# Spill-pass weights gathered straight into bf16 in a mixture-of-experts decoder layer on eight cores

**Profile.** One profiled execution on the slowest core, in us unless ns is written; L12 is line 12 of the kernel. 1 busy time (PEld: TensorE's weight loads), 2 busy tenths in 40 slices (PEclk: granted clock), 3 DMA queues, 4 the chain that ended last, 5 costly groups with the idle time before them and its releaser, 6 DMA issues.

```text
span 1729.5 us, 23466 instructions; the slowest of 8 cores (1692.3 to 1729.5 us)
## 1 busy us (share of the span) xinstructions
PE 954.0 (55%) x6681; PEld 600.4 (35%) x6681; DVE 819.3 (47%) x1545; ACT 610.9 (35%) x1046; POOL 694.3 (40%) x542
## 2 busy tenths in 40 slices
PE   0097858744946537435366651576676766667200
PEld 0043434333513213234243330454454544545100
DVE  1255645564744545333424445344454453545375
ACT  0055335213936424213233330334343343434222
POOL 1133333333343222113201113657777677674441
PEclk9999989865968666766667775778887878788555
DMA  6889899899988452792200004478878888778594
GB/s 191 232 196 223 185 198 198 157 163 183 186 159 170 76 152 92 227 315 63 65 13 19 19 19 128 152 244 258 273 257 254 275 252 276 251 253 287 178 317 167
DMA packets 127057, 316.60 MB, mean 183 GB/s; under 512 B 40010, under 2 KB 62310, under 8 KB 117716
## 3 DMA queue, kind: packets, MB, share of 16 engines
q0 software_dynamic: 57312, 109.24, 33.2%
q1 hardware_dynamic: 59780, 176.20, 29.6%
q10 hardware_dynamic: 9840, 29.65, 4.4%
HBM read 353.62 MB, written 80.30 MB: 251 GB/s over the span
## 4 chain that ended last, share of the span: by engine, by line
DMA 42%; issue 19%; PE 15%; DVE 13%; POOL 4%; ACT 4%; another core or an unknown queue 1%; DVEq 1%; ACTq 0%; SPq 0%; POOLq 0%
DMA arena<-ck,arena 21%; PE ps L1367 14%; DMA gbc<-ck,arena 10%; DMA yp<-arena 3%; DMA arena<-w_up,arena 2%; DMA arena<-w_gate,arena 2%; ACT arena L1300 1%; DVE arena L1142 1%; DVE arena L1128 1%; DVE arena L1126 1%; ACT arena L1306 1%; DVE arena L1017 1%; POOL arena L595 1%; DMA arena<-w_up 1%
## 5 line engine op out<-in xcount | busy, mean ns | idle before, releaser
L1367 PE MATMUL ps<-arena 128*128 128x512 bf16 (+5 forms) x4544 | 785.8, 335 | 351.9 <-DVE arena L1128 81.8
L1367 PEld LDWEIGHTS ps<-arena 128*128 128x128 bf16 (+2 forms) x4544 | 436.6, 121 | 644.4 <-issue 513.1
L531 POOL DMA_INDIRECT arena<-ck,arena x90 | 143.3, 1592 | 295.6 <-DMA arena<-ck,arena 273.2
L1370 PE MATMUL ps<-identb,arena 128*128 128x128 bf16 (+3 forms) x1272 | 103.9, 233 | 182.8 <-DVE arena L679 92.6
L1337 ACT ACTIVATE arena<-ps 64x512 f32<-64x512 f32 (+1 forms) x188 | 104.3, 595 | 235.8 <-DMA yrows<-arena 149.1
L1283 ACT ACTIVATE arena<-ps 128x512 bf16<-128x512 f32 (+1 forms) x320 | 145.2, 577 | 84.5 <-PE ps L1367 75.2
L1370 PEld LDWEIGHTS ps<-identb,arena 128*128 128x128 bf16 (+3 forms) x1272 | 83.0, 112 | 217.2 <-issue 203.3
L941 DVE RECIPROCAL arena<-ps 64x512 f32<-64x512 f32 x32 | 107.3, 3354 | 34.1 <-PE ps L1367 33.2
L564 POOL DMA_INDIRECT itab<-arena x34 | 33.7, 990 | 199.8 <-DVE arena L1009 168.6
L1126 DVE CAST arena<-arena 128x2048 bf16<-128x2048 f32 x30 | 38.0, 1266 | 157.7 <-DMA arena<-w_gate,arena 114.4
L1326 ACT ACTIVATE arena<-ps 128x1024 bf16<-128x1024 bf16 (+1 forms) x94 | 79.4, 886 | 70.7 <-issue 40.1
(11 more groups left out here) (226 smaller groups left out, 1207.4 us busy)
## 6 DMA issues: line engine op xcount, KB each, us to landing
arena<-w_gate SPq DMA_DIRECT2D x32, 1024.0 KB
arena<-w_up SPq DMA_DIRECT2D x32, 1024.0 KB
arena<-w_down SPq DMA_DIRECT2D x32, 1024.0 KB
arena<-xp SPq DMA_DIRECT2D x32, 512.0 KB
yrows<-arena ACTq DMA_DIRECT2D x32, 512.0 KB
yrows<-arena SPq DMA_DIRECT2D x60, 256.0 KB
arena<-w_in SPq DMA_DIRECT2D x8, 1536.0 KB, 9.9
yrows<-arena ACTq DMA_DIRECT2D x32, 256.0 KB
```

The source lines that it names most:

```text
L531: e.indirect_dma_start(compute_op=ALU.add, **piece).then_inc(s_G[h % 2], 16)
L1367: return e.matmul(out, lhsT=lhsT, rhs=rhs, start=start, stop=stop)
L1370: return e.transpose(out=out, in_=in_, identity=ident)
```

**Starting point.**

- three runs: 1732.8, 1740.22 (median), 1794.05 us
- profiled execution: 1731.06 us, span of its slowest core 1729.5 us
- busy, share of span: PE 55%, VectorE 47%, GpSimd 40%, ScalarE 35%
- 1200 to 1300 us (expert stage): PE 64.55, VectorE 48.31, ScalarE 39.19, GpSimd 72.25 us busy of 100, granted clock 0.81, DMA share 0.80
- chain that ended last: DMA 42%, issue 19%, PE 15%, VectorE 13%

**Computes.**

```python
def hier_moe(x, w_rg, b_rg, w_re, b_re, w_gate, w_up, w_down):
    ...   # group by argmax, top 2 of the 8 experts in it
    gates = jnp.sum(jax.nn.one_hot(eid, N_EXPERTS, dtype=jnp.float32) * w_top[..., None], axis=1)
    hg = jnp.einsum('td,edf->tef', x, w_gate)      # 32 x 1024 x 256
    hu = jnp.einsum('td,edf->tef', x, w_up)
    h = jax.nn.silu(hg) * hu * gates[:, :, None].astype(x.dtype)
    return jnp.einsum('tef,efd->td', h, w_down)    # 32 x 256 x 1024
```

**Modification.** The spill gathers write bfloat16 straight into the weight buffers that TensorE reads (the gather converts), so the three staging buffers, their clears and VectorE's three casts per spill pass go. TensorE waits for the gathers themselves. GpSimd, which waited for the casts before it gathered the next spill weights, now waits for the products of the previous spill pass. The freed space holds two more staging buffers for regular weights (five, was three) and a second pair of result buffers for regular passes. Small semaphores of an earlier stage are merged (left out below).

```diff
-        NWS = 3
-        wst3 = [AV(i * 8 * KiB, [128, 2048], F32) for i in range(NWS)]
+        NWS = 5
+        wst3 = [AV(o_ * KiB, [128, 2048], F32) for o_ in (0, 8, 16, 152, 160)]
...
-        ybuf = [AV((30 + 4 * i) * KiB, [128, 1024], F32) for i in range(3)]
+        ybuf = [[AV((o_ + 4 * k) * KiB, [128, 1024], F32) for k in range(2)] for o_ in (30, 168)]
+        ybufo = AV(38 * KiB, [128, 1024], F32)
...
-        ovst = [AV((152 + 8 * i) * KiB, [128, 2048], F32) for i in range(3)]
...  # SyncE
                     if q >= NWS:
                         e.wait_ge(s_wc, q - NWS + 1)
+                    elif q == 3:
+                        e.wait_ge(s_ovT, 3)
...  # GpSimd
-            for i in range(3):
-                e.memset(ap=ovst[i], constant=0.0).then_inc(s_oz, 1)
+            for W in (Wg[2], Wu[2], Wd[2]):
+                e.memset(ap=W.rearrange("p a b -> p (a b)"), constant=0.0).then_inc(s_oz, 1)
...
                 if j >= 1:
-                    e.wait_ge(s_oc, 3 * j - 1)
-                fetch(ovst[0], wg_r, 1, j, last_gu, s_og)
-                fetch(ovst[1], wu_r, 1, j, last_gu, s_ou)
+                    e.wait_ge(s_up, UNITS.index((1, j - 1)) + 1)
+                fetch(Wg[2].rearrange("p c f -> p (c f)"), wg_r, 1, j, last_gu, s_og)
+                fetch(Wu[2].rearrange("p c f -> p (c f)"), wu_r, 1, j, last_gu, s_ou)
                 if j >= 1:
-                    e.wait_ge(s_oc, 3 * j)
+                    e.wait_ge(s_D, YCH[UNITS.index((1, j - 1))])
                 for k in range(2):
-                    fetch(ovst[2][:, k * 1024:(k + 1) * 1024], wd_r, 2 + k, j, last_d, s_od[k])
+                    fetch(Wd[2][:, k, :], wd_r, 2 + k, j, last_d, s_od[k])
                 if j >= 2:
                     spill_store(j - 2)
...  # VectorE
-                early = u + 1 < NU and kind == UNITS[u + 1][0]
-                if early:
-                    cast_d(u)
-                if u + 1 < NU:
-                    cast_gu(u + 1)
+                if kind == 0:
+                    cast_d(n)
+                if u + 1 < NU and UNITS[u + 1][0] == 0:
+                    cast_gu(UNITS[u + 1][1])
...  # the multiplication of h
-                if not early:
-                    cast_d(u)
...  # ScalarE, list of tokens
-            e.wait_ge(s_lg, NT); e.wait_ge(s_rB, NT); e.wait_ge(s_ovT, 2)
+            e.wait_ge(s_lg, NT); e.wait_ge(s_rB, NT); e.wait_ge(s_ovT, 3)
...  # ScalarE, results_copied
-                    b = 2 if kind else ci
-                    if n >= 1:
-                        e.wait_ge(s_oy if kind else s_ys[ci], 16 * n)
+                    yb_ = ybufo if kind else ybuf[n % 2][ci]
+                    if kind:
+                        if n >= 1:
+                            e.wait_ge(s_oy, 16 * n)
+                    elif n >= 2:
+                        e.wait_ge(s_ys[ci][n % 2], 16 * (n // 2))
...  # TensorE, gate_up and down
-                    e.wait_ge(s_oc, 3 * n + 2)
+                    e.wait_ge(s_og, 16 * (n + 1)); e.wait_ge(s_ou, 16 * (n + 1))
...
-                    e.wait_ge(s_oc, 3 * n + 3)
+                    e.wait_ge(s_od[0], 16 * (n + 1)); e.wait_ge(s_od[1], 16 * (n + 1))
```

More of the change, by code:

```diff
@@ L321, in build_program @@
         s_wcv = sem("w_in_cast_by_vector"); s_hs = sem("head_block_sums")
-        s_cwT = sem("conv_w_transposed"); s_convw = sem("conv_w_copied")
+        s_smT = sem("small_transposes"); s_smE = sem("small_copies")
         s_vo = sem("vector_own"); s_ao = sem("scalar_own"); s_po = sem("pool_own")
@@ L332, in build_program @@
         s_cvp = sem("conv_products"); s_Hs = sem("h_copied"); s_ug = sem("conv_input"); s_cv = sem("conv_done"); s_halo = sem("halo_copied")
-        s_cpT = sem("halo_transposed"); s_cpo = sem("halo_out_copied"); s_cpd = sem("conv_prompt_stored"); s_sc = sem("state_loaded")
-        s_scT = sem("state_transposed"); s_prev = sem("state_copied"); s_csv = sem("new_state"); s_csT = sem("new_state_transposed")
+        s_cpd = sem("conv_prompt_stored"); s_sc = sem("state_loaded")
+        s_csv = sem("new_state")
         s_csd = sem("conv_sample_stored")
@@ L356, in build_program @@
         s_gi = sem("expert_tokens_loaded"); s_xl = [[sem("expert_rows%d_loaded%d" % (k, i)) for k in range(2)] for i in range(2)]; s_w = [sem("expert_part_loaded%d" % i) for i in range(NWS)]
-        s_wc = sem("expert_part_cast"); s_ys = [sem("expert_result_stored%d" % i) for i in range(2)]
+        s_wc = sem("expert_part_cast"); s_ys = [[sem("expert_result%d_stored%d" % (k, i)) for i in range(2)] for k in range(2)]
         s_oz = sem("spill_stage_cleared"); s_ot = [sem("spill_tokens_loaded%d" % i) for i in range(3)]; s_ox = [sem("spill_rows_loaded%d" % i) for i in range(2)]; s_og = sem("spill_gate_loaded")
-        s_ou = sem("spill_up_loaded"); s_od = [sem("spill_down_loaded%d" % i) for i in range(2)]; s_oc = sem("spill_part_cast")
+        s_ou = sem("spill_up_loaded"); s_od = [sem("spill_down_loaded%d" % i) for i in range(2)]
         s_oy = sem("spill_result_stored")
@@ L432, in sync_program @@
                 if t == 15:
-                    e.wait_ge(s_cpo, 1)
+                    e.wait_ge(s_smE, 2)
                     e.dma_start(out=cp, in_=misc8[0:2, :]).then_inc(s_cpd, 16)
@@ L436, in sync_program @@
                     e.dma_start(out=misc8[:], in_=sc).then_inc(s_sc, 16)
-            e.wait_ge(s_cpo, 2)
+            e.wait_ge(s_smE, 4)
             e.dma_start(out=cso, in_=misc8[:]).then_inc(s_csd, 16)
@@ L446, in sync_program @@
                 e.dma_start(out=gct[s], in_=c_g[t]).then_inc(s_gct[s], 16)
-            e.wait_ge(s_cv, 20); e.wait_ge(s_kTp, 16); e.wait_ge(s_qTp, 16); e.wait_ge(s_xTp, NT); e.wait_ge(s_cpT, 1); e.wait_ge(s_halo, 16); e.wait_ge(s_kr, NT)
+            e.wait_ge(s_cv, 20); e.wait_ge(s_kTp, 16); e.wait_ge(s_qTp, 16); e.wait_ge(s_xTp, NT); e.wait_ge(s_smT, 2); e.wait_ge(s_halo, 16); e.wait_ge(s_kr, NT)
             e.wait_ge(s_xn, NT); e.wait_ge(s_ksum, 1)
@@ L610, in spill_store @@
                 e.indirect_dma_start(out=yrows[:, :], out_offset=bass.IndirectOffsetOnAxis(ap=ovI[:, 4, j:j + 1], axis=0),
-                                     in_=ybuf[2], in_offset=None, bounds_check=last_y, oob_is_err=False).then_inc(s_oy, 16)
+                                     in_=ybufo, in_offset=None, bounds_check=last_y, oob_is_err=False).then_inc(s_oy, 16)
             for j in range(NOV):
@@ L633, in pool_program @@
             spill_store(NOV - 2); spill_store(NOV - 1)
-            e.wait_ge(s_ys[0], 16 * NE); e.wait_ge(s_ys[1], 16 * NE); e.wait_ge(s_oy, 16 * NOV); e.wait_ge(s_D, YCH[-1])
+            e.wait_ge(s_ys[0][0], 8 * NE); e.wait_ge(s_ys[0][1], 8 * NE); e.wait_ge(s_ys[1][0], 8 * NE); e.wait_ge(s_ys[1][1], 8 * NE); e.wait_ge(s_oy, 16 * NOV); e.wait_ge(s_D, YCH[-1])
             for i in range(NYG):
@@ L665, in vector_program @@
             e.tensor_scalar(out=trin[:], in0=tri[:], scalar1=-1.0, scalar2=BIG, op0=ALU.add, op1=ALU.mult).then_inc(s_eps, 1)
-            e.wait_ge(s_convw, 1)
+            e.wait_ge(s_smE, 1)
             for c in range(8):
@@ L756, in conv @@
                     own.wait()
-                    e.wait_ge(s_prev, 1)
+                    e.wait_ge(s_smE, 3)
                     own.mark(e.scalar_tensor_tensor(out=cs4[:, ct, :], in0=prevT[:, ct, :, 1], scalar=w1, in1=cs4[:, ct, :], op0=ALU.mult, op1=ALU.add))
@@ L1110, in vector_program @@
             e.tensor_tensor(out=wtop[:, 1, :], in0=wtop[:, 0, :], in1=gap, op=ALU.mult).then_inc(s_ovT, 1)
[L1113 to L1122, removed]
-                    if n >= 1:
[L1124 to L1135, removed]
-                    e.wait_ge(s_w[q % NWS], 16 * (q // NWS + 1))
[L1137 to L1142, removed]
+            def cast_gu(n):
+                if n >= 2:
+                    e.wait_ge(s_up, UNITS.index((0, n - 2)) + 1)
+                for part, dst in ((0, Wg[n % 2]), (1, Wu[n % 2])):
+                    q = 3 * n + part
+                    e.wait_ge(s_w[q % NWS], 16 * (q // NWS + 1))
+                    e.tensor_copy(out=dst.rearrange("p c f -> p (c f)"), in_=wst3[q % NWS]).then_inc(s_wc, 1)
@@ L1144, in vector_program, with cast_d @@
+            def cast_d(n):
+                if n >= 2:
+                    e.wait_ge(s_D, YCH[UNITS.index((0, n - 2))])
+                q = 3 * n + 2
+                e.wait_ge(s_w[q % NWS], 16 * (q // NWS + 1))
+                e.tensor_copy(out=Wd[n % 2].rearrange("p c f -> p (c f)"), in_=wst3[q % NWS]).then_inc(s_wc, 1)
             cast_gu(0)
@@ L1187, in scalar_program @@
             own = Own(e, s_ao)
-            e.wait_ge(s_cwT, 1)
-            e.activation(out=convw[:], in_=bank(0)[:, 0:20], func=AF.Copy).then_inc(s_convw, 1)
+            e.wait_ge(s_smT, 1)
+            e.activation(out=convw[:], in_=bank(0)[:, 0:20], func=AF.Copy).then_inc(s_smE, 1)
             e.wait_ge(s_eps, 1)
@@ L1238, in scalar_program @@
                 if g == 4:
-                    e.wait_ge(s_scT, 1)
```

(25 more changed lines are left out.)

**Forecast.** The prediction took the ring through the spill store to pace the kernel; 2.5 us more per turn, 29 x 2.5 = 72 us, less some 5 us for clears, gave 1,800 us, range 1,735 to 1,850.

**Effect.** New time over old: 1.053, so slower.

The changed kernel took 1842.93 us (median of 4 runs, 1840.33 to 1886.61) against 1748.62 us for the kernel before beside it. The ratio is 1.053, 95% interval 1.041 to 1.066: slower, inside the forecast range and 43 us above the forecast. In some executions the cores of one die run longer at a lower granted clock; the ratios leave these executions out and the medians do not, which matters most for a median of 1772.76 us further down.

The account below looks back on a forecast made before the run.

Parts of the forecast that it names:

- a ring of waits: Expert stage, through the single spill result buffer: 16.4 us in one turn before, predicted to grow by about 2.5 us.
- the rest of the change is off the path: Doubled regular result buffers, three casts (3.8 us a pair) off VectorE and deeper staging were said not to touch the ring.
- the growth per turn: Ring of the expert stage: about 2.5 us longer per turn, 29 x 2.5 = 72 us in all.
- the later release: GpSimd is released by the end of the spill's down product, 5.2 us later than by the cast.
- TensorE no longer meeting the casts: TensorE's part of the ring: without the casts it should give back some 1.5 us (estimate).
- a sooner landing of the store: Spill store: a less crowded queue may land it about 1 us sooner (estimate); 6.8 us was seen before.
- smaller clears at the start: Clears at the kernel's start: some 5 us taken off the 72 us.
- one ring is the pace: Expert stage: the ring through the spill store alone sets the pace, 474 us over 29 intervals, 16.3 us each.

**Why the prediction was right, and where its sum was off.**

**The main cause.** The change made GpSimd wait, in the middle of its in-order queue of gathers and stores, for the down product of the previous spill pass, where it used to wait for a VectorE cast some 5 us earlier. Everything behind that wait moved with it: the spill store that frees the single spill result buffer, and the gather of the next spill pass's token rows. With that one wait added to the kernel before, and nothing else changed, the kernel took 1924.6 us (ratio to the kernel before 1.111), more than the whole change. With the wait kept but moved, with the gathers and the store behind it, past the next pass's row gathers, the changed kernel took 1703.9 us (0.9815), and with a second down-weight buffer, so that the wait is met early, it was level with the kernel before (1.006, 0.998 to 1.013).

**Right: the place and the direction.** The prediction said that the change lengthens a ring of waits (result copy, down product, GpSimd's fetch, store, landing, next copy), because its release comes 5.2 us later than the cast. The trace after has that ring: copy to release grew from 6.37 to 10.99 us, and a turn from 16.42 to 20.96 us. ScalarE's wait for the store grew from 146.9 us (1100 to 1600 us) to 303.1 us (1100 to 1700 us).

**Right: the rest of the change is off the path.** With staging and regular result buffers put back as before, the changed kernel took 1839.45 us (1.061, 1.050 to 1.073), no different from the whole change. The converting gathers are not what made it slower either: with them in place and the wait out of the way the kernel was level (1.006) or faster (0.9815). Beside the wait alone (1924.6 us) the rest of the spill part, the dropped casts and the converting gathers, gave back some 85 us (1839.45 us); no run parts these two, and in the run that was level with the kernel before nothing of it is left to see.

**Mis-sized: the growth per turn.** Forecast was 2.5 us (5.2 for the later release, less 1.5 for TensorE no longer meeting the casts, less 1 for a sooner landing of the store, which is 2.7 to the tenth), hence 72 us; the two deductions were estimates that rested on no row. The growth over the 29 intervals of one core was 95.9 us, 3.3 us each; from copy to copy it was 4.54 us in the turn shown and 3.75 us over 27 turns of that core (16.71 to 20.46).

The term for TensorE failed. From the copy to the end of the product it took 10.65 us before and 10.69 after over these turns (11.58 and 10.99 in the turn shown), so it gave back nothing and not 1.5 us. TensorE, idle 7.41 us ahead of that stretch, ran at a granted clock of 0.50, which is 1.2 GHz of its 2.4, and the 36 matmuls at its end took 4.94 us while the clock rose; at 1.00 they had taken 3.67 us before. That is some 1 us per turn (medians 4.68 and 3.67); what kept the rest isn't resolved. The Trainium skill, TensorE: Matmul & The Clock Gate, section "HAM oscillation — how this bites in real kernels", describes a kernel whose waits between groups of matmuls put each group back at the low clock; the 0.50 behind the 7.41 us wait agrees.

The landing erred the other way. From the store to the next copy the time fell by 1.6 us over these turns (7.54 to 5.99) and not by 1, though by only 0.6 in the turn shown. The down gathers took 0.3 us more (2.71 to 3.02), which the forecast had at nothing; the first of them took 1.50 us instead of 0.99 in the turn shown. That the errors of the two estimates partly cancel is luck.

**Mis-sized: the clears.** The forecast took 5 us off for smaller clears at the start. They gave nothing: three clears of the same number of elements took 8.5 us in the 2-byte type and 7.5 us in the 4-byte type (the rows stand below).

**Wrong: that one ring is the pace.** The prediction named the ring through the store as the pace of the kernel before and after. With the store issued ahead of the gathers ScalarE's wait for the store was gone, and the changed kernel still took 1837.53 us (1.060): a second ring of 20.4 us, through the next pass's row gather, hangs on the same wait, and TensorE waited 250.4 us for those rows. In the kernel before the same move cut ScalarE's wait for the store from 146.9 to 2.2 us and left the time where it was (1.003, 0.998 to 1.008), with new waits in place of old ones. So the forecast was right for the wait and incomplete on what the wait holds up; what shared the pace of 16.3 us before stays open, and that the second ring is about as long as the first, so that the forecast of one held for both, was luck.

**What to carry to other kernels.**

When a staging buffer and its cast are dropped, the buffer's next fill has to wait for the last reader instead of the cast, and on an engine that issues in order that wait holds up every later transfer in its queue. So, before removing the stage, list what stands behind the fill in the queue; put the fill as late as its reader allows, behind transfers that are ready earlier, or give it a second buffer. When a ring is opened and the time stays put, look for a second ring of equal length through the same wait before dropping the theory.

**What the runs showed of the hardware.**

GpSimd's issue of an indirect gather took 1.5 to 2 times as long while a VectorE cast ran beside it, although the indices move nothing. The gate gather had a median of 2015 ns in the kernel before and 1012 ns in the changed kernel, whose VectorE has three casts fewer per pair (durations in ns, least, median, most):

```profile
L603 POOL DMA_INDIRECT arena<-w_gate,arena x30: 1008/2015/2373, 1089.6 to 1570.9; - x30
```

```profile
L605 POOL DMA_INDIRECT arena<-w_gate,arena x30: 1008/1012/1693, 1100.2 to 1690.3; - x30
```

The number of casts is not what decides it. With all casts kept and only the wait added to the kernel before, the same gather had a median of 1012 ns too (first line below); with the casts gone and the down gathers moved, it had 1858 ns on core 6 (second line).

```profile
L603 POOL DMA_INDIRECT arena<-w_gate,arena x30: 1008/1012/1020, 1094.2 to 1760.6; - x30
```

```profile
L605 POOL DMA_INDIRECT arena<-w_gate,arena x30: 990/1858/1863, 1076.2 to 1534.6; - x30
```

What decides it is whether a cast runs at that moment. In one core's trace of each of the eight kernels, no spill weight gather without a cast of a 128x2048 tile beside its first 0.98 us took over 1032 ns, and those with one had medians of 1495 to 1858 ns (1781 before, 1496 after).

The Trainium skill, DMA: Bandwidth & Descriptors, section "SWDGE vs HWDGE vs iDMA", says that GpSimd writes its descriptors through SBUF state from which VectorE locks it out in some of its modes. The split by casts agrees with that; in which mode the casts ran, no trace here shows.

GpSimd's clears went by elements and not by bytes: 128x2048 in float32 took a median of 2775 ns, in bfloat16 2877 ns. The clears of 128x1024 in the kernel before took a mean of 952 ns in either type.

```profile
L578 POOL MEMSET arena<- x3: 1805/2775/2877, 1069.0 to 1074.5; 128x2048 f32 x3
```

```profile
L580 POOL MEMSET arena<- x3: 2777/2877/2880, 1078.5 to 1084.0; 128x2048 bf16 x3
```
